# A four-layer decoder trunk on one core: the gate products of the RG-LRU blocks behind the block's last chunk, and that chunk's tanh and multiplication ahead of the gates' activations

## The chip, the cores and the metric

The kernel runs on one core of one Trainium2 chip. The metric is the device time of one execution in microseconds. Before the change it is 3280.51 us, the median of three runs (3278.51 to 3281.19).

## The reference

A trunk of four layers works on a prompt of 1024 positions and on 8 sample rows, which share the weights; x has 1024 columns. Each layer is `x + W_out(mixer(RMSNorm(x)) * silu(gate))`. The mixers are retention, differential attention, RG-LRU and retention again. The change touches only the RG-LRU layer, the third. Its core, cut to what matters:

```
xb, g = split(h @ w_in, 2)                       # 1536 columns each
xconv = conv_b + sum(xc[:, k:k+T] * conv_w[k] for k in range(4))
r = sigmoid(xblk @ wa + ba)                      # 12 blocks of 128 x 128
i = sigmoid(xblk @ wx + bx)
log_a = -8 * r * softplus(-lam);  a = exp(log_a)
b = sqrt(-expm1(2 * log_a)) * (i * xconv)
hs[t] = a[t] * hs[t-1] + b[t]                    # scan over the positions
out = (hs * silu(g)) @ w_out
```

## The kernel before

Everything is fp32. The activations lie transposed, with 128 columns of the model on the partitions and T = 1032 positions (1024 + 8) along the free axis, cut into three chunks of 384, 384 and 264 positions. A projection is done in units: one unit is 128 output columns, so 8 tiles of 128 x 128 weights, and one unit is three chunks. To multiply fp32 by way of a cheaper format, each operand is split into a high and a low part, and every product is three matmuls (high x high, L285; high x low, L286; low x high, L287), so 24 matmuls a chunk. The high part of a unit's weights is made by ScalarE in two halves (`split_hi`, L232), the low part by GpSimd in two halves (`split_lo`, L241); TensorE waits in `unit_chunk` for the low half that it needs. The raw weights come by DMA issued by SyncE (`load_w`, L224).

Two PSUM banks take the chunks in turn: chunk c of unit j goes to bank (j + c) mod 2. A chunk can start when the chunk two before it has been evicted (semaphore `unit_ev`). The two units of a block have the banks 0 1 0 and 1 0 1.

The RG-LRU layer has 12 blocks of 128 columns, numbered n = 0 to 11. Block n has two units: u0 (the convolution's input) and u1 (the silu gate g). The orders are written out by hand, one per engine, and each engine works strictly through its own:

- TensorE (`lru_pe`): the chunks u0c0, u0c1, u0c2, u1c0, u1c1, then the gate products of r and i (six products, L1860, into six other banks, after a wait for the convolution), then u1c2, then the next block. The six products appear as up to twelve matmuls in the trace.
- ScalarE (`lru_act`): `split_hi` of the block's own u1, the three copies of u0 out of PSUM (L1893), `split_hi` of the next block's u0, the tanh of u1c0 and of u1c1 (`g_tanh`, L1882), then `gates_act`: six tanh of the gates (L1910), exp (L1914) and tanh (L1915, which releases VectorE), the tanh of u1c2, and the square root (L1919, with a load of its function table). A wait for the eviction of u1c2 ends the block.
- VectorE (`lru_dve`): the convolution (L1962 to L1979), the multiplication that evicts u1c0 and that of u1c1 (`g_mul`, L1989), then `states`: three operations on a whole block (L2004 to L2006), the multiplication that evicts u1c2, a product (L2012), the scan (L2014) and small copies (L2017 to L2019).
- GpSimd (`lru_pool`): for each block `split_lo` of its u1, `split_lo` of the next block's u0, then the block's product h * g (L2041), which waits for the scan. So the `split_lo` of block n+1's u1 stands behind the product of block n.
- SyncE (`lru_sp`): the store of the product, the gates' weights of block n+2 and the raw weights, in that order.

Block 0 and the last block differ. Block 0's u0 is done at the end of the layer before, and the gates' activations and the states of block 11 are done later, inside the output projection that follows (`tail`), which on TensorE begins straight after block 11.

Of the kernel before, what the change touches and what calls it, by code (L numbers as in the profile page):

```python
# [145 lines left out]
def trunk(nc, A, LAYERS=4):  # L146
    ctx = ExitStack()
    with ctx:
# [3 lines left out]
        def sem(name):  # L152
            return ctx.enter_context(nc.semaphore(name))
# [36 lines left out]
        unit_ev = sem("unit_ev")  # L190
# [11 lines left out]
        def ev_val(u, c):  # L202

            return u * NC_ + (c + 1 + CR)

        def ps_val(u, c):

            return u * NC_ + (c + 1 + CR_PS)
# [388 lines left out]
        def prior(n):  # L597
            return n + 1

        def done(n):  # L600
            return n + 2
# [1194 lines left out]
        def lru_at(n):  # L1796
            return (Pos(LU, n, 2), Pos(0, n, 1), Pos(0, n, 2), Pos(0, n, 3), Pos(0, n, 6))
# [48 lines left out]
        def lru_pe(pe):  # L1846
            def block(n, slot, pair, first=False):
                unit, n1, n2, n3, n6 = lru_at(n)
                for s in range(6):
                    if not (first and s < NC_):  # L1850
                        unit_chunk(pe, unit, s // NC_, s % NC_, LF)
                    if s == 4:
                        pe.wait_ge(l_set, 1)
                        pe.wait_ge(l_xc, done(n1.at(0)))
                        pe.wait_ge(l_wl[slot], pair * 32 + 32)
                        pe.wait_ge(l_tg, prior(n6.at(0)))
                        for c in range(NC_):
                            c0, w = CHUNKS[c]
                            for x in range(2):
                                nc.tensor.matmul(bank[2 + 3 * x + c][:, 0:w], wax[:, slot, x, :], xcv[:, c0:c0 + w],  # L1860
                                                 start=True, stop=True).then_inc(l_gt, 1)

            block(0, 0, 0, True)
            block(1, 1, 0)
            for i in range(1, LRU_B // 2):
                block(i * 2, 0, i)
                block(i * 2 + 1, 1, i)
            out_pe(pe, 2, LU + LRU_IN, [(6, 0), (7, KT)], LAST == 2)
# [5 lines left out]
        def lru_act(act):  # L1874
            def block(n, first=False, last=False):
                unit, n1, n2, n3, n6 = lru_at(n)

                def g_tanh(c):
                    c0, w = CHUNKS[c]
                    act.wait_ge(unit_ps, ps_val(unit.at(1), c))  # L1880
                    act.wait_ge(l_pr, prior(n1.at(0)))
                    act.activation(lg[:, c0:c0 + w], unit_bank(1, c)[:, 0:w], ACT.Tanh, scale=0.5).then_inc(l_th, 1)  # L1882

                if not first:
                    split_hi(act, unit, unit, 1)
                act.wait_ge(l_xc, prior(n1.at(0)))
                for c in range(NC_):
                    c0, w = CHUNKS[c]
                    act.wait_ge(unit_ps, ps_val(unit.at(0), c))
                    wp = min(w, SEQ - c0)  # L1890
                    if wp < w:
                        act.activation(xs8, unit_bank(0, c)[:, wp:w], ACT.Copy)
                    act.activation(xpad[:, 3 + c0:3 + c0 + wp], unit_bank(0, c)[:, 0:wp], ACT.Copy).then_inc(unit_ev, 1)  # L1893
                split_hi(act, unit, unit, 2)
                g_tanh(0)
                g_tanh(1)
                if last:
                    g_tanh(2)
                    fill_high(act, FILL_AT[2] + 1, 0)
                    return  # L1900
                gates_act(n, g_tanh)
                act.wait_ge(unit_ev, ev_val(unit.at(1), 2))

            def gates_act(n, g_tanh=None):
                unit, n1, n2, n3, n6 = lru_at(n)
                for c in range(NC_):
                    c0, w = CHUNKS[c]
                    for x in range(2):
                        act.wait_ge(l_gt, n6.at(2 * c + x) + 13)
                        act.activation((gtr, gti)[x][:, c0:c0 + w], bank[2 + 3 * x + c][:, 0:w], ACT.Tanh, scale=0.5,  # L1910
                                       bias=lp[:, LBA + x:LBA + x + 1]).then_inc(l_tg, 1)
                act.wait_ge(l_tg, done(n6.at(5)))
                act.wait_ge(l_h, prior(n1.at(0)))
                act.activation(ga, gtr, ACT.Exp, scale=lp[:, LNY:LNY + 1], bias=lp[:, LNY:LNY + 1])  # L1914
                act.activation(gtr, gtr, ACT.Tanh, scale=lp[:, LY:LY + 1], bias=lp[:, LY:LY + 1]).then_inc(l_at, 1)  # L1915
                if g_tanh is not None:
                    g_tanh(2)
                act.wait_ge(l_m, done(n1.at(0)))
                act.activation(gm, gm, ACT.Sqrt, scale=0.25).then_inc(l_sq, 1)  # L1919

            block(0, True)
            for n in range(1, LRU_B - 1):
                block(n)
            block(LRU_B - 1, last=True)

            def tail(act):
                gates_act(LRU_B - 1)

            def states(act):
                act.wait_ge(l_oev, 1)  # L1930
                act.dma_start(A["lru_cols"], lout.rearrange("p n c -> p (n c)")).then_inc(l_ost, 16)

            out_act(act, 2, LU + LRU_IN, LU + LRU_IN, [(6, 0), (7, KT)], LAST == 2, beside={5: tail, 8: states}, begun=True)
# [23 lines left out]
        def lru_dve(dve, ch):  # L1957
            ch.link(nc.vector.memset(xpad[:, 0:3], 0.0))

            def block(n, last=False):  # L1960
                unit, n1, n2, n3, n6 = lru_at(n)
                ch.link(nc.vector.tensor_copy(lp, lpar[:, bass.ds(n, 1), :].rearrange("p a c -> p (a c)")))  # L1962
                dve.wait_ge(unit_ev, ev_val(unit.at(0), 2))
                dve.wait_ge(l_gt, n6.at(0) + 12)
                cs = lp[:, LC0:LC0 + 24].rearrange("p (b r) -> p b r", r=3)
                oc = lo[:, OCS:OCS + 24].rearrange("p (b r) -> p b r", r=3)
                nc.vector.tensor_copy(lo[:, OC:OC + 3], xpad[:, SEQ:SEQ + 3])
                nc.vector.tensor_copy(oc[:, :, 0:2], cs[:, :, 1:3])
                nc.vector.tensor_copy(oc[:, :, 2], xs8)
                for k in range(4):  # L1970
                    tap = lp[:, LW + k:LW + k + 1]
                    src_s = cs[:, :, k] if k < 3 else xs8
                    if k == 0:
                        nc.vector.tensor_scalar(xcv[:, SEQ:T], src_s, tap, lp[:, LB:LB + 1], ALU.mult, ALU.add)
                        ins = nc.vector.tensor_scalar(xcv[:, 0:SEQ], xpad[:, 0:SEQ], tap, lp[:, LB:LB + 1], ALU.mult,
                                                      ALU.add)
                    else:
                        nc.vector.scalar_tensor_tensor(xcv[:, SEQ:T], src_s, tap, xcv[:, SEQ:T], ALU.mult, ALU.add)
                        ins = nc.vector.scalar_tensor_tensor(xcv[:, 0:SEQ], xpad[:, k:k + SEQ], tap, xcv[:, 0:SEQ],  # L1979
                                                             ALU.mult, ALU.add)  # L1980
                    if k < 3:
                        ch.link(ins)
                ins.then_inc(l_xc, 1)

                def g_mul(c):
                    c0, w = CHUNKS[c]
                    dve.wait_ge(l_th, done(n3.at(c)))
                    dve.wait_ge(unit_ev, ev_val(unit.at(1), c) - 1)
                    nc.vector.scalar_tensor_tensor(lg[:, c0:c0 + w], lg[:, c0:c0 + w], 1.0,  # L1989
                                                   unit_bank(1, c)[:, 0:w], ALU.add, ALU.mult).then_inc(unit_ev, 1)  # L1990

                g_mul(0)
                g_mul(1)
                if last:
                    stage_dve(dve, stage_of(2), FILL_AT[2] + 1, 0, 0.5, 0)
                    g_mul(2)
                    stage_dve(dve, stage_of(2), FILL_AT[2] + 1, 0, 0.5, 1)
                    return
                states(n, g_mul)

            def states(n, g_mul=None):
                unit, n1, n2, n3, n6 = lru_at(n)
                dve.wait_ge(l_at, done(n1.at(0)))
                ch.link(nc.vector.tensor_tensor(gm, ga, ga, ALU.mult))  # L2004
                nc.vector.scalar_tensor_tensor(gm, gm, 1.0, gtr, ALU.add, ALU.mult).then_inc(l_m, 1)
                ch.link(nc.vector.scalar_tensor_tensor(gti, gti, 1.0, xcv, ALU.add, ALU.mult))  # L2006
                if g_mul is not None:
                    g_mul(2)
                dve.wait_ge(l_sq, done(n1.at(0)))
                dve.wait_ge(l_pr, prior(n1.at(0)))  # L2010
                nc.vector.tensor_tensor(tmp_s, ga[:, SEQ:T], lp[:, LH0:LH0 + NS], ALU.mult)
# [156 lines left out]
```

## Time and profile before

| what | value |
|---|---|
| median of three runs | 3280.51 us (3278.51 to 3281.19) |
| the profiled execution's own time | 3279.73 us |
| its span, first to last instruction | 3277.9 us |
| mean granted TensorE clock | 0.983 of full speed |
| PE busy | 3150.1 us, 96% |
| DVE busy | 1359.8 us, 41% |
| ACT busy | 1197.6 us, 37% |
| POOL busy | 560.3 us, 17% |

PE is TensorE's matmuls, PEld its weight loads, DVE VectorE, ACT ScalarE, POOL GpSimd, SP SyncE. The busy time of PE has modelled ends and says little on how near PE is to its limit; the distance between the starts of two matmuls says more. A row of the timeline gives the start, the duration, the engine, the line of the code and the operation, how many instructions are merged into it, and in square brackets how long the engine had been idle and who released it. "arena" is the name of the one buffer in which all tiles of the blocks lie.

### The profile page before, as it was taken

The page shows a single profiled execution, that of the slowest core. Times are in us where ns is not written, and L with a number is a line of the kernel's source. Part 1 is how long each engine was busy: PE and PEld are TensorE (multiplying, and loading weights), DVE is VectorE, ACT ScalarE, POOL GpSimd, SP SyncE. Part 2 cuts the span into 40 slices and gives each one's busy share as a digit, 9 for nine tenths or more (in the row PEclk, how much of TensorE's full clock was granted, in tenths as well). Part 3 has the DMA queues.
Part 4 walks back from the last instruction along what each step waited for, and adds up shares of the span by engine and source line. Part 5 has one row for each costly group of instructions (what it writes and reads, how often), then busy time and mean ns, then how long its engine had stood idle before and what let it go on. Part 6 is the DMA issues. An engine that isn't in the chain of part 4 may idle for free.

```text
span 3277.9 us, 50860 instructions
## 1 busy us (share of the span) xinstructions
PE 3150.1 (96%) x19786; PEld 2806.0 (86%) x19786; DVE 1359.8 (41%) x3416; ACT 1197.6 (37%) x2501; POOL 560.3 (17%) x432
## 2 busy tenths in 40 slices
PE   6999999999998999999979899989899999999999
PEld 5979798887997888888859899979797979898799
DVE  3241513226344444444445677753524151322631
ACT  3232323223234555554543555532323232322421
POOL 1112021110211111011101222322111211111021
PEclk8999999999999999999989999989999999999999
DMA  5848586676323444444453122232144242424632
GB/s 168 251 151 248 167 241 195 205 247 202 128 60 115 142 139 149 149 142 142 149 185 93 34 63 64 63 108 60 44 128 125 86 149 89 145 83 157 218 126 81
DMA packets 529297, 450.24 MB, mean 137 GB/s; under 512 B 24802, under 2 KB 464098, under 8 KB 529058
## 3 DMA queue, kind: packets, MB, share of 16 engines
q1 hardware_dynamic: 422978, 325.24, 32.0%
q10 hardware_dynamic: 106080, 121.74, 10.9%
q8 instruction: 159, 2.61, 0.3%
q14 instruction: 80, 0.66, 0.1%
HBM read 348.05 MB, written 165.97 MB: 157 GB/s over the span
## 4 chain that ended last, share of the span: by engine, by line
PE 85%; DVE 7%; ACT 3%; issue 2%; DMA 2%; SPq 0%; POOL 0%; ACTq 0%; DVEq 0%
PE psum L285 21%; PE psum L286 21%; PE psum L287 21%; PE psum L918 3%; PE psum L914 3%; PE psum L1321 2%; PE psum L1348 2%; DVE Hl L325 2%; PE psum L910 2%; DVE hraw L369 2%; PE psum L893 1%; PE psum L1337 1%; DVE hraw L419 1%; PE psum L1860 1%; PE psum L1391 1%
## 5 line engine op out<-in xcount | busy, mean ns | idle before, releaser
L285 PE MATMUL psum<-Hh,Wh 128*128 128x384 f32 (+1 forms) x4896 | 1634.7, 334 | 84.7 <-DVE Hl L325 27.3
L286 PE MATMUL psum<-Hl,Wh 128*128 128x384 f32 (+1 forms) x4896 | 1575.8, 322 | 0.0
L287 PE MATMUL psum<-Hh,Wl 128*128 128x384 f32 (+1 forms) x4896 | 1575.2, 322 | 0.0
L285 PEld LDWEIGHTS psum<-Hh,Wh 128*128 128x128 f32 x4896 | 931.9, 190 | 137.5 <-issue 50.6
L241 POOL TENSOR_TENSOR Wl<-wraw,Wh 128x512 fp32r<-128x512 f32 (+1 forms) x416 | 531.7, 1299 | 2521.0 <-ACT Wh L232 2519.9
L286 PEld LDWEIGHTS psum<-Hl,Wh 128*128 128x128 f32 x4896 | 933.0, 191 | 6.2 <-issue 0.3
L287 PEld LDWEIGHTS psum<-Hh,Wl 128*128 128x128 f32 x4896 | 930.7, 190 | 0.0
L232 ACT ACTIVATE Wh<-wraw 128x512 fp32r<-128x512 f32 (+1 forms) x416 | 235.3, 616 | 266.6 <-PE psum L287 150.4
L427 DVE TENSOR_TENSOR xT<-psum,xT 128x384 f32<-128x384 f32 x168 | 86.3, 514 | 293.2 <-PE psum L287 292.5
L318 ACT ACTIVATE Hh<-hraw 128x384 fp32r<-128x384 f32 (+1 forms) x252 | 116.5, 489 | 145.3 <-DVE hraw L419 74.2
L973 ACT ACTIVATE hraw<-psum 128x384 f32<-128x384 f32 (+1 forms) x96 | 44.0, 458 | 315.3 <-PE psum L287 315.3
L1095 DVE SCALAR_TENSOR_TENSOR arena<-arena 128x512 f32<-128x512 f32 x128 | 102.3, 850 | 110.3 <-ACT arena L1008 110.3
L1059 DVE COPY arena<-psum 128x384 f32<-128x384 f32 (+1 forms) x96 | 48.6, 506 | 211.9 <-PE psum L893 211.9
L1589 ACT ACTIVATE arena<-arena 128x256 f32<-128x256 f32 (+7 forms) x128 | 98.2, 769 | 86.5 <-DVE arena L1654 86.3
L325 DVE TENSOR_TENSOR Hl<-hraw,Hh 128x384 fp32r<-128x384 f32 (+1 forms) x252 | 119.4, 509 | 14.4 <-ACT Hh L318 13.9
L918 PE MATMUL psum<-arena 128*128 128x512 f32 x256 | 120.3, 592 | 0.0
L979 ACT ACTIVATE arena<-psum 128x384 f32<-128x384 f32 (+1 forms) x96 | 44.0, 458 | 208.8 <-PE psum L287 208.8
L1054 DVE TENSOR_SCALAR arena<-psum,arena 128x384 f32<-128x384 f32 (+1 forms) x48 | 27.5, 574 | 211.3 <-PE psum L893 211.3
L575 DVE TENSOR_SCALAR arena<-arena 128x1 f32<-128x1 f32 x72 | 11.1, 154 | 250.2 <-ACT hraw L1003 250.2
L1650 DVE CUSTOM_DVE_ANT_0 arena<-psum,arena 128x256 f32<-128x256 f32 (+7 forms) x128 | 91.9, 754 | 50.0 <-PE psum L1321 48.5
L914 PE MATMUL psum<-arena 128*128 128x512 f32 x224 | 105.3, 592 | 0.0
L918 PEld LDWEIGHTS psum<-arena 128*128 128x128 f32 x256 | 48.6, 190 | 61.2 <-issue 61.2
(200 smaller groups left out, 2864.9 us busy)
## 6 DMA issues: line engine op xcount, KB each, us to landing
wraw<-in_ret_w_in SPq DMA_DIRECT2D x96, 512.0 KB, 4.3
scratch_kc<-in_cache_kt SPq DMA_DIRECT2D x64, 512.0 KB, 6.4
scratch_vc<-in_cache_vt SPq DMA_DIRECT2D x64, 512.0 KB, 6.8
arena<-in_state_ret ACTq DMA_DIRECT2D x64, 512.0 KB, 7.0
out_ret_state_sample<-arena ACTq DMA_DIRECT2D x64, 512.0 KB, 5.1
arena<-scratch_kc SPq DMA_DIRECT2D x64, 512.0 KB, 4.3
arena<-scratch_vc SPq DMA_DIRECT2D x64, 512.0 KB, 4.4
scratch_on<-arena ACTq DMA_DIRECT2D x78, 256.0 KB, 2.4
```

Source lines behind the costliest of these rows:

```text
L232: act.activation(Wh[:, j % 2, x], wraw[:, j % 2, x], ACT.Copy).then_inc(w_hi, 1)
L241: pool.tensor_tensor(Wl[:, j % 2, x], wraw[:, j % 2, x], Wh[:, j % 2, x].bitcast(F32), ALU.subtract)\
L285: nc.tensor.matmul(out, hi, xh, start=(k == 0), stop=False)
L286: nc.tensor.matmul(out, hi, xl, start=False, stop=False)
L287: last = nc.tensor.matmul(out, lo, xh, start=False, stop=(k == kt - 1))
L318: act.activation(Hh[:, k, c0:c0 + w], hraw[:, n % HR, 0:w], ACT.Copy).then_inc(h_hi, 1)
L325: nc.vector.tensor_tensor(Hl[:, k, c0:c0 + w], hraw[:, n % HR, 0:w], Hh[:, k, c0:c0 + w].bitcast(F32), ALU.subtract).then_inc(h_lo, 1)
L914: last = nc.tensor.matmul(OB[:, :], qdT[:, r % 2, x, :], St[:, x, :], start=False, stop=(x == 1))
L918: last = nc.tensor.matmul(sbk[:, :], ktok[:, r, x * P:(x + 1) * P], vtok[:, r, :], start=True, stop=True)
L1095: last = nc.vector.scalar_tensor_tensor(sring[:, b % 4, x, :], vbr[:, b % 4, :], kT[:, x, SEQ + b:SEQ + b + 1], sring[:, b % 4, x, :], ALU ...
L1589: act.activation(x, x, ACT.Exp, bias=nm2[:, s % 2, m:m + 1], accum_out=(l8[:, s:s + 1], l1[:, s % 2:s % 2 + 1])[m]).then_inc(d_ex, 1)
L1650: nc.vector.tensor_tensor_reduce(out=(S0[t % 3], S1[t % 2])[m][:, 0:W], in0=SSC[m][:, 0:W], in1=strip[:, SEQ - W:SEQ], scale=1.0, scalar=- ...
```

## The change

TensorE does the gate products behind all six chunks of the block (after u1c2) and no longer between u1c1 and u1c2. ScalarE does the tanh of u1c2 ahead of the gates' activations; the wait for its eviction at the end of the block goes. VectorE does the multiplication that evicts u1c2 right behind that of u1c1, ahead of the wait for the gates' activations. No instruction is added or taken away otherwise, and the GpSimd and SyncE programs stay as they are. The last block and the tail change in the same way on TensorE.

```diff
@@ lru_pe, block
                     if not (first and s < NC_):
                         unit_chunk(pe, unit, s // NC_, s % NC_, LF)
-                    if s == 4:
+                    if s == 5:
                         pe.wait_ge(l_set, 1)
                         pe.wait_ge(l_xc, done(n1.at(0)))
@@ lru_act, block and gates_act
                 g_tanh(0)
                 g_tanh(1)
+                g_tanh(2)
                 if last:
-                    g_tanh(2)
                     fill_high(act, FILL_AT[2] + 1, 0)
                     return
-                gates_act(n, g_tanh)
-                act.wait_ge(unit_ev, ev_val(unit.at(1), 2))
-
-            def gates_act(n, g_tanh=None):
+                gates_act(n)
+
+            def gates_act(n):
...
-                if g_tanh is not None:
-                    g_tanh(2)
                 act.wait_ge(l_m, done(n1.at(0)))
@@ lru_dve, block and states
-                states(n, g_mul)
-
-            def states(n, g_mul=None):
+                g_mul(2)
+                states(n)
+
+            def states(n):
...
-                if g_mul is not None:
-                    g_mul(2)
                 dve.wait_ge(l_sq, done(n1.at(0)))
```

## Rows read from the trace of the kernel before

**Rows 1.** The page: busy time and share of the engines; the chain that ended last

```profile
PE 3150.1 (96%) x19786; PEld 2806.0 (86%) x19786; DVE 1359.8 (41%) x3416; ACT 1197.6 (37%) x2501; POOL 560.3 (17%) x432
...
PE 85%; DVE 7%; ACT 3%; issue 2%; DMA 2%; SPq 0%; POOL 0%; ACTq 0%; DVEq 0%
```

**Rows 2.** Windows, gates of block 0 to block 10: length, each engine's busy us, clock, DMA

```profile
1851.81:2120.17 268.36, 266.33 (x1561) 249.06 (x1561) 193.57 (x251) 141.46 (x220) 80.80 (x50) 1.00 0.22 65
```

**Rows 3.** Timeline of PE: gates of block 0; of block 4 and what follows; of block 5

```profile
1851.81 0.56 PE L1860 MATMUL psum<-arena 128*128 128x384 f32 x1
...
1959.13 3.64 PE L1860 MATMUL psum<-arena 128*128 128x384 f32 x12
...
1962.41 0.48 PE L285 MATMUL psum<-Hh,Wh 128*128 128x264 f32 x1
...
1965.51 0.34 PE L285 MATMUL psum<-Hh,Wh 128*128 128x384 f32 x1
...
1970.01 0.41 PE L285 MATMUL psum<-Hh,Wh 128*128 128x384 f32 x1
...
1977.33 0.41 PE L285 MATMUL psum<-Hh,Wh 128*128 128x384 f32 x1
...
1986.25 0.56 PE L1860 MATMUL psum<-arena 128*128 128x384 f32 x1 [0.28 <-issue]
```

**Rows 4.** Timeline of GpSimd in blocks 4 and 5: the product, then the split of u1

```profile
1973.57 2.41 POOL L2041 TENSOR_TENSOR arena<-arena 128x1032 f32<-128x1032 f32 x1 [14.14 <-DVE arena L2014]
1975.94 2.52 POOL L241 TENSOR_TENSOR Wl<-wraw,Wh 128x512 fp32r<-128x512 f32 x2
```

**Rows 5.** Timeline of ScalarE in blocks 4 and 5

```profile
1964.48 1.24 ACT L1915 ACTIVATE arena<-arena 128x1032 f32<-128x1032 f32 x1
...
1968.29 1.07 ACT L1919 ACTIVATE arena<-arena 128x1032 f32<-128x1032 f32 x1 [0.89 <-DVE arena L2005]
...
1981.82 1.16 ACT L232 ACTIVATE Wh<-wraw 128x512 fp32r<-128x512 f32 x2 [3.97 <-DMA wraw<-in_lru_w_in]
...
1984.29 0.49 ACT L1882 ACTIVATE arena<-psum 128x384 f32<-128x384 f32 x1
```

**Rows 6.** Timeline of VectorE: g_mul(0) of block 0; block 4's states; block 5's convolution's end

```profile
1851.62 0.55 DVE L1989 SCALAR_TENSOR_TENSOR arena<-arena,psum 128x384 f32<-128x384 f32 x1
...
1965.75 1.24 DVE L2004 TENSOR_TENSOR arena<-arena 128x1032 f32<-128x1032 f32 x1 [5.35 <-ACT arena L1915]
...
1969.44 0.43 DVE L1989 SCALAR_TENSOR_TENSOR arena<-arena,psum 128x264 f32<-128x264 f32 x1
...
1983.77 2.38 DVE L1979 SCALAR_TENSOR_TENSOR arena<-arena 128x1024 f32<-128x1024 f32 x1
```

**Rows 7.** Timeline of PE elsewhere in the kernel: the first matmul after an idle stretch

```profile
799.02 0.66 PE L285 MATMUL psum<-Hh,Wh 128*128 128x384 f32 x1 [2.65 <-DVE Hl L325]
...
989.86 0.45 PE L285 MATMUL psum<-Hh,Wh 128*128 128x384 f32 x1 [1.78 <-POOL Wl L241]
...
2321.24 0.59 PE L285 MATMUL psum<-Hh,Wh 128*128 128x264 f32 x1 [2.90 <-DVE xT L427]
```

**Rows 8.** Windows behind these, and behind rows 9's 2154.86, columns as in rows 2

```profile
799.02:802.07 3.05, 3.05 (x9) 2.87 (x10) 3.05 (x7) 1.31 (x4) 0.00 (x0) 0.50 0.86 267
2321.24:2324.50 3.26, 3.14 (x9) 2.23 (x9) 2.66 (x6) 1.55 (x3) 0.00 (x0) 0.50 0.00 0
989.86:993.00 3.14, 3.14 (x18) 3.14 (x19) 2.65 (x3) 1.50 (x4) 2.96 (x3) 1.00 0.02 0
2154.86:2160.05 5.19, 5.19 (x23) 5.19 (x24) 1.32 (x4) 0.00 (x0) 0.00 (x0) 0.50 0.33 101
```

**Rows 9.** Timeline around u1c2 of the last block: ScalarE, then PE

```profile
2151.17 1.15 ACT L232 ACTIVATE Wh<-wraw 128x512 fp32r<-128x512 f32 x2 [12.26 <-DMA wraw<-in_lru_w_out]
...
2154.86 0.56 PE L285 MATMUL psum<-Hh,Wh 128*128 128x264 f32 x1 [4.34 <-DVE arena L1989]
...
2168.46 0.44 PE L285 MATMUL psum<-Hh,Wh 128*128 128x384 f32 x1 [0.23 <-POOL Wl L241]
```

## The prediction

> **What bounds the kernel now.** I read the busy times and the chain of waits first. TensorE is busy for 96% of the span and carries 85% of the chain [rows 1]: the reader is to see that only what holds up TensorE costs time, and that 1.9 of 3.3 ms lie outside the layer that changes. Then the timeline of TensorE in the RG-LRU blocks. The gates of block 0 start at 1851.81, those of block 10 268.36 us later [rows 2, 3], so a block takes 26.84 us, at a granted clock of 1.00.
>
> Inside a block I count from the start of its gate products, called G (1959.13 for block 4). The rest of [rows 3] gives: u1c2 at G+3.28, the next block's u0c0 at G+6.38, its u0c1 at G+10.88, its u1c0 at G+18.20, its gates at G+27.12. A 264-wide chunk takes some 2.95 us behind dense work and 3.10 behind the gates; of u0c0's 4.50 us, 4.19 are work (24 matmuls at 0.175 us) and 0.3 a wait for the eviction of u1c2. That is little slack for gain. What the change does to the order is best seen on the other engines, which are 37% and 41% busy over the kernel but are chained to each other in a block:
>
> - ScalarE ends the tanh that releases VectorE at 1965.72 = G+6.6; VectorE's g_mul(2) is at 1969.44 and costs its queue 0.34 (the next instruction starts at 1969.78). The square root ends at 1969.36, before g_mul(2) starts, so without g_mul(2) the next step could start there [rows 5, 6].
> - The scan releases GpSimd's product at 1973.57 = G+14.44. The product takes 2.41 us, and only then comes the low part of the next u1's weights at 1975.94, 2.52 us in two halves, so the first half is there at G+18.07. TensorE starts u1c0 at G+18.20 [rows 3, 4]. So TensorE arrives today just as the weights do. That is the row that decides.
> - The last step of the next block's convolution ends at 1986.15 = G+27.02, and its gates start 0.1 later, at 1986.25 [rows 3, 6]. In other blocks (ten between G+24.8 and G+27.06) it is up to 2.2 us earlier, by how the next weights' split falls beside it. So VectorE is near its limit too.
>
> **The change part by part.**
>
> *Removed waits.* u1c2 is evicted before the next u0c1 wants its bank: the 0.3 us wait goes. ScalarE no longer waits for that eviction (done at 1969.87), so its split of u1 starts some 0.5 us earlier, at the end of the square root. Both help only something that the next step wants.
>
> *u1c2 ahead of the gates.* TensorE does the same work in a block, but measured from the gates it now has one chunk less before the next u1c0. From G: gates 3.28 (as to u1c2 now), u0c0 4.19 + 0.2 for its first matmul, to G+7.67; u0c1 4.19, to 11.86; u0c2 wants the copy of u0c0 out of its bank, which follows the split of u1 on ScalarE (sqrt end G+10.23, split 1.1, copy 0.5: 11.9), so it starts at 12.0 and ends at 15.0.
>
> *The weights of u1c0.* The path from G over the gates' tanh, states and scan to the product is the same but for 0.34 us of g_mul(2), which now runs in VectorE's idle time ahead of it (5.35 us of waiting before L2004 [rows 6]; ScalarE's tanh, under 0.49 us, likewise fits in before the first gate product is done). Product at G+14.10, first half of the split done at 14.44 + 2.41 + 1.22 - 0.34 = G+17.73, u1c0 at G+17.86. TensorE now stands idle from G+15.0 to G+17.86: 2.85 us from start to start, in every block from 1 to 10. Behind the late product are queued the splits of u1 and of the next u0, and behind its store SyncE's loads; they keep their distances to it and are wanted later than now, so they add nothing.
>
> *What the idle does to the clock.* After an idle stretch of 2.65 us the clock is 0.50 for the next 3.05 us, that is 1.2 instead of 2.4 GHz; the 3.26 us that followed 2.90 us of idle are alike, while after 1.78 us of idle it stayed at 1.00 [rows 7, 8]. All three come behind dense matmuls, as ours would; my 2.85 from start to start would stand as 2.65 of idle in such a row. At 0.50 a matmul of 384 takes 0.32 us and not 0.175: 3.3 us at that level hold 10 of u1c0's 24, which costs 10 x 0.145 = 1.5, with the slow first one 1.6. I take that value, which both rows of such a length show; the other end is nothing. The Trainium skill (TensorE: Matmul & The Clock Gate, section "Why this matters for your kernels") warns only of idle gaps longer than this one between bursts; by it the clock would hold and the time would be the first rival's. The rows speak against it.
>
> *u1c0, u1c1, u1c2.* u1c0 ends at 17.86 + 4.2 + 1.6 = 23.66, u1c1 at 27.85. u1c2 needs u1c0 evicted by g_mul(0), which stands behind the convolution on VectorE and had the gates' 3.3 us as cover until now. The convolution keeps its distance to the scan, so it ends at G+24.5 to 26.7 (0.34 less than now), mean 25.6; the tanh of u1c0 ends at 1984.78 = G+25.65 now, 25.3 then [rows 5]; g_mul(0) takes 0.55 [rows 6] and TensorE 0.14 after it: u1c2 from G+26.4 to 27.4. That is hidden behind 27.85, by 0.45 us at worst. u1c2 takes 2.95, and the gates start at G+30.85.
>
> A block then takes 30.85 in place of 26.84: +4.0 us, ten times from block 0's gates to block 10's: +40.1.
>
> *The two ends.* Block 0: u1c1 is done at 1851.81, g_mul(0) ends at 1852.17 [rows 3, 6], so u1c2 starts at 1852.3 and the gates 3.05 later, at 1855.35: G moves by +3.55, of which 3.1 is u1c2 done earlier. Block 11: its u1c2 waits for g_mul(0) and that for a load of the output projection's weights, whose split is at 2151.17; u1c2 starts at 2154.86 = G+34.69 of block 10 [rows 3, 9]. That load hangs on the store of block 10's product, 0.34 earlier by G. TensorE is idle longer there, and the gates, hidden in that idle now, come behind u1c2 (3.3 us). But behind u1c2 TensorE waits today for fills and for the split at 2168.46, together some 3 us (the last part in [rows 9]), and the gates take that place. I take 0 for them; if not covered, up to +3.3.
>
> Sum: 40.1 + 3.55 - 0.34 = +43.3. Against the profiled execution's 3279.73 (span 3277.9 and 1.8 around it) that is 3323.0; this execution is 0.8 below the median of the runs, so 3323.8 for the median. Forecast: 3323.5 us, 1.3% slower.
>
> **The rivals.**
>
> *The clock holds.* Idle 2.85 us in each block and nothing behind it. Then u1c1 is done at G+26.3, and g_mul(0) decides in some three blocks of ten (27.35) while the others go at 26.4; mean 26.65, gates at G+29.65, +2.8 a block. 28.1 + 3.2: 3311.8. For it: after 1.78 us the clock held. Against: the rows of 2.65 and 2.90. Mixed blocks lie between, near 3318.
>
> *The clock stays low longer.* Behind the idle stretch of 4.34 us [rows 9] it stayed at half for 5.19 us [rows 8]. So long a fall would cost (5.19 - 3.3) / 2 = 0.9 more in each block, or the exposed gates of the last block: 3327 to 3333. For it: nothing but that one longer stretch.
>
> *The other side: the weights are there in time.* If the split of u1 ran ahead of the product, or the gates' chain to the scan took 3 us less, TensorE would find its weights at G+15.0. With VectorE's convolution likewise early, only the removed waits would count: 0.3 us in eleven blocks and some 0.4 in the three where the gates wait for the convolution (block 5 in [rows 3]), 4.5 in all: 3276. It decides from a first half at G+15.0; it is at G+17.7, and GpSimd's order is not touched. Even with it, g_mul(0) stands between convolution and u1c2. Hardly possible.
>
> *Nothing changes*, because the extra idle is taken up by the wait of the last block: that wait hangs on the product of block 10, so it moves along. I see no place that gives 30 us back.
>
> **How the numbers follow.** Clock falls in nearly all blocks: 0.60. Clock holds or falls in some: 0.25. Low longer, or the end exposed: 0.10. Weights in time: 0.02. No change: 0.03. Each of the first three is slower by much more than the 0.2% (6.6 us) that a measurement of this kernel can tell from no change: slower 0.95, same 0.03, faster 0.02. The range takes in the clock that holds, 3308, and the long one, 3333.
>
> **What would show it.** Starts of L1860 in the middle blocks 30.9 us apart; before u1c0 (24 rows after u0c2) an idle of some 2.65 us released by GpSimd's L241; then a granted clock of 0.50 for about 3 us; no idle before u1c2; the product at G+14.1; no 0.3 us before u0c1. I am wrong on the clock if the starts are 29.7 apart with an idle before u1c2 released by L1989, and wrong on the mechanism if they are under 28.

## The result and the profile after

Over four runs of each, the changed kernel takes 3320.26 us (3318.76 to 3321.81) and the kernel before 3279.51 us. The ratio is 1.0125, with a 95% interval of 1.0113 to 1.0137: 1.2% slower, some 41 us. The forecast was 3323.5 us, in a range of 3308 to 3333.

The page of the changed kernel, busy times and the chain that ended last, answers to [rows 1]:

```profile
PE 3161.5 (95%) x19786; PEld 2820.9 (85%) x19786; DVE 1367.0 (41%) x3416; ACT 1196.5 (36%) x2501; POOL 557.8 (17%) x432
...
PE 86%; DVE 7%; issue 3%; ACT 2%; DMA 1%; SPq 0%; POOL 0%; ACTq 0%; DVEq 0%
```

No engine has more instructions; the span is longer, 3319.1 us, and the share of "issue" in the chain has gone from 2% to 3%. The windows of the changed kernel answer to [rows 2, 8]: from the gates of block 0 to those of block 10, and 3.2 us that begin 0.59 us behind the start of one u1c0 (length, each engine's busy us, clock, DMA):

```profile
1855.55:2162.94 307.39, 279.02 (x1562) 264.84 (x1561) 199.67 (x250) 140.39 (x220) 78.35 (x50) 0.94 0.19 56
1966.15:1969.34 3.19, 3.19 (x11) 3.19 (x11) 3.12 (x8) 0.00 (x0) 0.54 (x1) 0.50 0.84 244
```

Ten blocks take 307.39 us in place of 268.36, so 30.74 each, and the mean clock in them is 0.94 in place of 1.00. Inside a block the timeline of TensorE answers to [rows 3]; the gates of block 3, then u1c0 of block 4, then its gates:

```profile
1947.76 0.48 PE L1860 MATMUL psum<-arena 128*128 128x384 f32 x1
...
1965.56 0.41 PE L285 MATMUL psum<-Hh,Wh 128*128 128x384 f32 x1 [2.84 <-issue]
...
1978.50 0.81 PE L1860 MATMUL psum<-arena 128*128 128x384 f32 x2
```

With G = 1947.76, TensorE idles 2.84 us and starts u1c0 at G+17.80; the eleven idle stretches of blocks 1 to 11 are all 2.84 us long. In blocks 1 to 10 there is none before u0c1 and none before u1c2. The profile puts the stretch down to "issue". That GpSimd ends it is seen in its own timeline, which answers to [rows 4]:

```profile
1961.87 2.37 POOL L2037 TENSOR_TENSOR arena<-arena 128x1032 f32<-128x1032 f32 x1 [18.23 <-DVE arena L2010]
1964.19 1.26 POOL L241 TENSOR_TENSOR Wl<-wraw,Wh 128x512 fp32r<-128x512 f32 x1
```

The first half of the split ends at 1965.45, and u1c0 starts 0.11 later. ScalarE and VectorE, in the same block, answer to [rows 5, 6]: the split of the next u0, which waits for its load, and g_mul(0) behind the tanh. ScalarE:

```profile
1970.28 1.16 ACT L232 ACTIVATE Wh<-wraw 128x512 fp32r<-128x512 f32 x2 [7.07 <-DMA wraw<-in_lru_w_in]
```

VectorE:

```profile
1973.27 0.55 DVE L1986 SCALAR_TENSOR_TENSOR arena<-arena,psum 128x384 f32<-128x384 f32 x1 [1.12 <-ACT arena L1882]
```

g_mul(0) ends at 1973.82 = G+26.06, and u1c2 starts only at 1975.59 = G+27.83: it is hidden. In blocks 1 to 10 it ends between G+25.9 and G+27.1. The last block answers to [rows 9]:

```profile
2196.92 0.56 PE L285 MATMUL psum<-Hh,Wh 128*128 128x264 f32 x1 [6.00 <-DVE arena L1986]
...
2210.19 0.44 PE L285 MATMUL psum<-Hh,Wh 128*128 128x384 f32 x1 [0.23 <-POOL Wl L241]
```

The idle before u1c2 is 6.00 us, where it was 4.34. From u1c2 to the matmul that waits for the split are 13.27 us, before 13.60, although the gate products now lie in between. Two idle stretches of 1.57 and 0.94 us that lay there before are gone, and the clock is low for 4.75 us behind the start of u1c2 in place of 5.88.

### The profile page after: what moved, and what is told of

Its sections match the earlier page's. It is cut to its first block, busy times and chain, and to the rows that moved or that the text cites. A ratio compares the mean times of both kernels' runs of the same rounds, so it can differ in the third digit from the quotient of the medians.

```text
span 3319.1 us, 50860 instructions
## 1 busy us (share of the span) xinstructions
PE 3161.5 (95%) x19786; PEld 2820.9 (85%) x19786; DVE 1367.0 (41%) x3416; ACT 1196.5 (36%) x2501; POOL 557.8 (17%) x432
## 4 chain that ended last, share of the span: by engine, by line
PE 86%; DVE 7%; issue 3%; ACT 2%; DMA 1%; SPq 0%; POOL 0%; ACTq 0%; DVEq 0%
PE psum L285 22%; PE psum L286 21%; PE psum L287 21%; PE psum L918 3%; PE psum L914 3%; PE psum L1321 2%; PE psum L1348 2%; DVE Hl L325 2%; PE psum L910 2%; DVE hraw L369 2%; PE psum L893 1%; PE psum L1860 1%; PE psum L1337 1%; DVE hraw L419 1%; PE psum L1391 1%
## 5 line engine op out<-in xcount | busy, mean ns | idle before, releaser
L241 POOL TENSOR_TENSOR Wl<-wraw,Wh 128x512 fp32r<-128x512 f32 (+1 forms) x416 | 529.7, 1295 | 2520.6 <-ACT Wh L232 2519.5
```

Of the source, the lines that this page charges most:

```text
L241: pool.tensor_tensor(Wl[:, j % 2, x], wraw[:, j % 2, x], Wh[:, j % 2, x].bitcast(F32), ALU.subtract)\
```

## The experiments

Each kernel was timed against the unchanged one on the same chip. The unchanged kernel's own runs spread from 3276.6 to 3285.1 us in the first set and from 3275.4 to 3286.2 in the second, and what lies ahead of the blocks moves as well: the last idle stretch before the gates of block 0 that is over 5 us long ends anywhere between 1835.5 and 1844.9 us, with the same code ahead of it in all nine profiles. So the distance between the gates of block 0 and of block 10 (268.36 us unchanged, 307.39 changed) says more on the blocks than the total.

**TensorE kept busy while it waits** (in the changed kernel).

```diff
                 for s in range(6):
+                    if s == NC_ and not first:
+                        pe.wait_ge(l_tg, prior(n6.at(0)))
+                        for w in (384, 384, 384, 384, 128):
+                            nc.tensor.matmul(bank[2][:, 0:w], ident[:, :], xT[:, 0, 0:w], start=True, stop=True)
```

> The changed kernel, with five plain fp32 products (4 x 384 and 1 x 128 columns of x by the identity, into a free bank, results unused) on TensorE between u0c2 and u1c0 of blocks 1 to 11. They fill the 2.84 us in which TensorE waits there for the low half of u1's weights; nothing else moves. Theory (1.4 of the 3.9 us a block are the clock that falls to half behind that idle stretch): the granted clock stays at 1.00 in the blocks, the starts of the gates are some 29.4 us apart in place of 30.74 (29.3 from TensorE, up to 29.9 where g_mul(0) decides), so 3305 to 3308. Rival (the clock costs nothing here, the period is set by VectorE's chain): 30.7 apart, 3320. Rival (the added products delay u1c0): over 31.

Measured: 3314.41 us, ratio to the unchanged kernel 1.01 (1.0084 to 1.0117). The window of its ten blocks, columns as before:

```profile
1859.61:2156.36 296.75, 293.00 (x1662) 266.60 (x1661) 198.02 (x250) 140.50 (x220) 79.50 (x50) 1.00 0.20 58
```

One u1c2 in its timeline of TensorE:

```profile
1975.31 0.36 PE L285 MATMUL psum<-Hh,Wh 128*128 128x264 f32 x1 [0.65 <-DVE arena L1990]
```

The clock is 1.00 again and a block takes 29.68 us, 1.06 less than with the idle stretch. The fall of the clock does cost time, and the first rival falls. In four of the ten blocks g_mul(0) is in time, and there the gates are 29.22 to 29.23 us apart, 1.5 less than 30.74: that is the price of the clock. The mean gains less because in four of ten blocks g_mul(0) is now late, by 0.65 to 0.77 us, as here. The total lies over 6 us above the range expected: 2.8 of them come from these blocks, and block 0's gates start 4.06 us later than in the profile of the changed kernel, in code that is the same.

**The split of u1 ahead of the product on GpSimd** (in the changed kernel).

```diff
-            block(0, (1,))
-            for n in range(1, LRU_B - 1):
-                block(n, (0, 1))
-            for j in range(2):
-                split_lo(pool, Pos(LU, LRU_B - 1, 2), j + 1)
+            split_lo(pool, Pos(LU, 0, 2), 2)
+            for n in range(0, LRU_B - 1):
+                split_lo(pool, Pos(LU, n + 1, 2), 1)
+                product(n)
+                split_lo(pool, Pos(LU, n + 1, 2), 2)
```

> The changed kernel, with GpSimd doing the low split of the next block's u1 ahead of the block's product h*g instead of behind it. Theory (the idle before u1c0 is the split queued behind the product): the split runs at G+11.3 to 13.8, the product keeps its place at G+14.3, the idle before u1c0 goes. What is late next is g_mul(0), which stands behind the convolution and the tanh of u1c0; that tanh stands behind the split of the next u0, which waits for its load: u1c2 at G+25.9 and the gates 28.8 us apart if the clock holds, some 29.5 to 30.3 if it falls behind the new idle of 2.4 us. 3301 to 3316. Rival (the product is delayed by the split in front of it and nothing is won): 30.7 and 3320. Rival (the split was the only bound): 26.5 to 27 and under 3285.

Measured: 3352.58 us, ratio 1.022 (1.0201 to 1.024); ten blocks take 335.97 us. That is worse than every theory said. The timelines in one block; GpSimd, the split of u1:

```profile
1930.85 5.27 POOL L241 TENSOR_TENSOR Wl<-wraw,Wh 128x512 fp32r<-128x512 f32 x2 [16.79 <-ACT Wh L232]
```

VectorE, an operation on 8 elements ahead of the scan:

```profile
1931.68 1.14 DVE L2009 TENSOR_TENSOR arena<-arena 128x8 f32<-128x8 f32 x1
```

ScalarE, the split of the next u0, and what it waited for:

```profile
1944.77 1.15 ACT L232 ACTIVATE Wh<-wraw 128x512 fp32r<-128x512 f32 x2 [9.29 <-DMA wraw<-in_lru_w_in]
```

TensorE, u1c2:

```profile
1948.46 0.56 PE L285 MATMUL psum<-Hh,Wh 128*128 128x264 f32 x1 [5.06 <-DVE arena L1986]
```

The idle before u1c0 is gone, as the theory said. But the split now runs beside VectorE's product and scan, which read two arrays, and takes 5.27 us in place of 2.52 [rows 4]; a VectorE operation on 8 elements is held for 1.14 us meanwhile (0.17 in the changed kernel). The scan ends at G+15.1 in place of 14.0, and the product waits for the split in front of it: it starts 2.3 us later (G+16.4 in place of 14.1), and with it the store, the loads behind it on SyncE, the split of u0, the tanh of u1c0 and g_mul(0): 5.06 us of idle before u1c2, with a low clock behind. The Trainium skill (SBUF — State Buffer, section "SBUF: two separate sides") says that VectorE, when it reads two SBUF inputs, and GpSimd take turns on one pair of ports for a whole instruction each; these rows agree with it.

**The same, and the loads ahead of the store on SyncE.**

```diff
...
+            weights(1)
+            for n in range(0, LRU_B - 1):
+                if n + 2 < LRU_B:
+                    weights(n + 2)
+                store_states(sp, n)
+                if n + 2 < LRU_B:
+                    gates(sp, n + 2, n % 2)
...
```

> As the kernel before it in this set, and SyncE also issues the raw weights of block n+2 ahead of the store of block n's product instead of behind it. Theory (with the weights there early, the tanh of u1c0 follows u1c0 itself, and g_mul(0) only waits for the convolution, which ends near G+23): u1c2 follows u1c1 with little or no idle, the gates 26.4 to 27.0 us apart, 3276 to 3284, that is the time of the unchanged kernel. Rival (the convolution behind the scan, the late copies and GpSimd's operations still ends at G+25 or later): 28 to 29 apart, 3295 to 3305.

Measured: 3339.68 us, ratio 1.0177 (1.016 to 1.0194); ten blocks take 320.92 us. Before u1c2:

```profile
1949.29 0.56 PE L285 MATMUL psum<-Hh,Wh 128*128 128x264 f32 x1 [3.81 <-DVE arena L1980]
```

ScalarE's tanh is early now, but the convolution ends only at G+26.6, because GpSimd's operations follow each other closely and VectorE's small copies stand still beside each: copies of 3 and 8 elements ahead of the convolution take 1.20 and 1.27 us, in the kernel before this one 0.17. The idle before u1c2 is 3.8 us in all ten blocks and a low clock follows it: 32.1 us a block. The theory falls. The rival (28 to 29 us a block) is right in its mechanism but too low in its size: the convolution ends 1.6 us behind the G+25 at which its range begins, and it left the clock out.

**TensorE's half of the change alone** (in the unchanged kernel).

```diff
-                    if s == 4:
+                    if s == 5:
                         pe.wait_ge(l_set, 1)
```

> The unchanged kernel with TensorE's half of the change alone: the gate products stand behind u1c2, while the tanh and the multiplication of u1c2 stay behind the gates' activations. Theory (the whole loss lies in TensorE's order; moving the tanh and the multiplication ahead wins 0.34 us a block at most): the wait moves from u1c0 to u0c1, whose bank is not free until G+10.9, with 3.1 us of idle there and the same fall of the clock; gates 30.9 to 31.1 us apart, 3321 to 3325. Rival (the loss comes from the tanh and the multiplication moved ahead of the gates' activations): near the unchanged kernel, 3280.

Measured: 3335.42 us, ratio 1.0161 (1.0144 to 1.0178); ten blocks take 318.77 us. Before u0c1 and before the next u1c2:

```profile
1968.95 0.41 PE L285 MATMUL psum<-Hh,Wh 128*128 128x384 f32 x1 [3.03 <-DVE arena L1989]
...
1986.65 0.36 PE L285 MATMUL psum<-Hh,Wh 128*128 128x264 f32 x1 [0.41 <-DVE arena L1989]
```

The idle lies where the theory put it. A block takes 31.9 us and not 31: g_mul(0) adds 0.4, and in every third block the clock stays low for some 6 us behind the start of u0c1 and not 3.4. These ten blocks account for 8 to 10 of the 10 us by which the total lies above the expected range. So the tanh and multiplication moved ahead are worth 1.1 us a block once TensorE's order is changed, more than my 0.34.

**ScalarE's and VectorE's half alone** (in the changed kernel, so that TensorE has its old order).

```diff
-                    if s == 5:
+                    if s == 4:
                         pe.wait_ge(l_set, 1)
```

> The unchanged order on TensorE (gate products between u1c1 and u1c2) with the other half of the change alone: tanh and multiplication of u1c2 ahead of the gates' activations. Theory (they then wait for u1c2, which ends 3 us behind the gate products, with the gates' activations queued behind): VectorE is released at G+12.6 in place of 6.6, the split's first half comes at G+23.8 and TensorE idles 5.6 us before u1c0, the clock falls behind it; gates 33.5 to 35 us apart, 3350 to 3365. So this half alone is worse than both together, and TensorE's half alone likewise (3335 against 3320): neither half carries the loss by itself. Rival (this half is harmless or wins its 0.34 us a block): 3277 to 3281.

Measured: 3344.65 us, ratio 1.019 (1.0175 to 1.0206); ten blocks take 325.97 us, 32.6 each. Worse than both halves together, as expected, so that each half alone costs more than the whole change. But it is below the range that I gave: TensorE does not idle 5.6 us in one place but in two, which together are 3.6 to 5.2 us. The first stretch is before u0c2, the second before u1c0, in block 4 and, last, in a later block:

```profile
1970.71 0.36 PE L285 MATMUL psum<-Hh,Wh 128*128 128x264 f32 x1 [2.27 <-ACT arena L1893]
...
1976.73 0.65 PE L285 MATMUL psum<-Hh,Wh 128*128 128x384 f32 x1 [2.88 <-issue]
...
2076.81 0.41 PE L285 MATMUL psum<-Hh,Wh 128*128 128x384 f32 x1 [2.90 <-issue]
```

**The product shortened** (in the changed kernel). The product h * g is done on 8 of the 1032 positions and left out on the others.

```diff
-                pool.tensor_tensor(pb, hb, lg, ALU.mult).then_inc(l_pr, 1)
+                pool.tensor_tensor(pb[:, 0:8], hb[:, 0:8], lg[:, 0:8], ALU.mult).then_inc(l_pr, 1)
```

> The changed kernel, with GpSimd's product h*g of each block done on 8 of the 1032 positions only (the rest is left out), which takes its 2.4 us out of the chain between the scan and the split of u1's weights. Nothing else moves. Theory (the idle before u1c0 is the product plus the split behind the scan): the first half of the split is there at G+15.6 in place of 17.7, the idle before u1c0 falls from 2.84 us to about 0.7, the clock stays at 1.00, the loads come 2.3 us earlier and with them the tanh of u1c0, the copies on VectorE are held up once less; u1c2 at G+24.1 to 24.6 and the gates 27.0 to 27.6 us apart: 3281 to 3290. Rival (VectorE's chain from the scan over the convolution to g_mul(0) sets the period whatever GpSimd does, as in the two kernels that reordered the split): an idle stretch of over 1 us before u1c2 released by g_mul, 29 us or more apart, 3300 or more.

Measured: 3289.46 us, ratio 1.0027 (1.0015 to 1.0039). The window of its ten blocks:

```profile
1852.34:2133.20 280.86, 265.88 (x1562) 248.79 (x1561) 188.04 (x250) 140.37 (x220) 53.08 (x50) 1.00 0.21 62
```

The waits before one u1c0 and before its u1c2, in the timeline of TensorE:

```profile
1980.28 0.41 PE L285 MATMUL psum<-Hh,Wh 128*128 128x384 f32 x1 [0.69 <-issue]
...
1989.75 0.36 PE L285 MATMUL psum<-Hh,Wh 128*128 128x264 f32 x1 [0.81 <-DVE arena L1986]
```

The idle before u1c0 is 0.69 us and the clock is 1.00, as expected. A block takes 28.09 us, 0.5 more than the range expected and under the rival's 29: in all ten blocks an idle stretch of 0.52 to 0.99 us is left before u1c2. In nine of them g_mul(0) follows the convolution at once, which ends at G+24.5 to 24.7. So 2.65 of the 3.90 us that a block lost hang on these 2.2 us of GpSimd: roughly 2.15 of idle and 1.5 of clock, less the 0.8 that g_mul(0) now takes back. The rest, 1.25, is about the 0.69 left and the mean of 0.81 before u1c2, less the wait of 0.3 before u0c1 that the change removes. VectorE's chain is thus not the bound of the changed kernel but the next one, at some 28.1 us a block. Weights that came earlier still would not move g_mul(0), so by these rows the changed order stays slower than the old one; no run with the weights fully in time and nothing else moved shows it.

**A version that beats both** (in the unchanged kernel).

```diff
                     if more or x == 0:
                         weights(n + (x + 1))
+                        if not more:
+                            load_w(sp, Pos(LU + LRU_IN), 0, w_block(wout, 0, KT, 0))
                         store_states(sp, n + x)
...
-            out_sp(sp, 2, wout, LU + LRU_IN, LU + LRU_IN, [(6, 0), (7, KT)], None, late_wait=lru_stage_wait)
+            out_sp(sp, 2, wout, LU + LRU_IN, LU + LRU_IN, [(6, 0), (7, KT)], None, loaded=1, late_wait=lru_stage_wait)
```

> A version to beat both: the unchanged order in the blocks, and the first weights of the output projection are loaded by SyncE ahead of the store of block 10's product, not behind the stage loads of the projection. Theory: the tanh of u1c0 and u1c1 in block 11 no longer stand behind a split that waits for this load, so the idle of 4.34 us before the last u1c2 and the low clock behind it go: 4.3 + 24 x 0.1 = 6.7 us less, 3273 to 3275, 0.2% faster. Rival (the idle only moves to the fills of the projection's first chunk, which wait for their stage loads): within 1 us of the unchanged kernel.

Measured: 3273.52 us against 3281.45, ratio 0.9978 (0.9968 to 0.9988), faster by 0.2%, as expected. From the gates of block 11 to the projection's first chunk:

```profile
2147.32 3.71 PE L1862 MATMUL psum<-arena 128*128 128x384 f32 x12 [0.45 <-issue]
...
2155.53 0.41 PE L285 MATMUL psum<-Hh,Wh 128*128 128x384 f32 x1 [1.57 <-DVE Hl L325]
```

That is 8.21 us, where the unchanged kernel takes 15.18 (2146.87 to 2162.05): the idle of 4.34 us and the low clock behind it [rows 8, 9] are gone, and the wait for the fills kept its length, so it moved along. The rival falls.

## Why the prediction was right

The step that decided was the one on GpSimd, and it came out within 0.1 us: u1c0 starts at G+17.80 (predicted 17.86), behind the first half of the split, with 2.84 us of idle (predicted 2.65 as the profile counts it). The sign in the profile was another than I had named: the stretch is put down to "issue" and not to L241, and only GpSimd's own rows show the releaser. That the product is what makes the split late was shown by shortening it.

The clock fell in all eleven blocks, not at the start of u1c0 but 0.59 us behind it in block 4 (1966.15), for 3.4 us. From u1c0 to the gates are 12.94 us, where the unchanged kernel's pieces give 8.48 for the two chunks and 3.0 for u1c2: 1.46 for the clock (predicted 1.6). Keeping TensorE busy brought the clock back, and the block without the fall then took 29.68 us, where the rival of the clock that holds had summed 29.65.

g_mul(0) was hidden behind u1c1, as said. In the kernels with one of the two bounds eased, it is what was late next, by 0.2 to 0.8 us in five of ten blocks where TensorE was kept busy, and by 0.5 to 1.0 us in all ten with the product shortened.

Term by term: ten blocks +39.03 (predicted 40.1); block 0's gates at 1855.55 in place of 1851.81, of which 0.47 is there before the blocks start (the first idle stretch ends at 1838.39, before at 1837.92), so +3.27 (3.55); from block 10's gates to block 11's u1c2 33.98 us for 34.69, -0.71 (-0.34; the split that follows the load starts 0.70 earlier by G, and the product's end only 0.38, so the rest arose between the product's store and the landing of the load); the stretch from there to the matmul behind the split, gate products and all, -0.33 (0). Together 41.3, and the two spans differ by 41.2; the 0.47 ahead of the blocks is given back behind them.

The weakest step was the clock, and there luck had a part. I took it from two rows where it fell and one where it held, and on the length of the idle alone. The kernel with ScalarE's and VectorE's half alone shows that the length does not settle it: behind 2.88 us of idle the clock fell, behind 2.90 it held (below). The trace of the kernel before could have shown it already: it has a second idle stretch of 1.78 us, before 1819.19, behind which the clock fell (below), beside the one of [rows 7] behind which it held. Nor do all three rows come behind equally dense work: in the 10 us ahead of the idle stretch before 2321.24 TensorE was busy for only 7.6. In the changed kernel the clock fell each time, in eleven blocks of equal length; the fall moves from 0.65 us behind the start of u1c0 in block 1 to 0.45 in block 11, so the loop and the falls keep almost the same step. Why it always fell is not settled. Had it held, the time would have come near the first rival's 3311.8 us: inside the range, but not for the forecast's reason.

One reading in passing was wrong and carried nothing: the layer that changes has its weights loaded between 1785 and 2296 us, so some 2.7 of the 3.3 ms lie outside it, not 1.9.

## What to carry to other kernels

When work is moved behind other work on the busiest engine, count again from the moved piece: what is released by it (here weights, by way of three engines) can be late by almost as much as the piece moved back (here 2.84 us of idle for gates of 3.28), even if the engine does the same sum of work. A loop of waits over several engines that is as long as the period has no slack, though each of them has idle time: in the ten blocks before the change VectorE was busy for 72%, ScalarE for 53% and GpSimd for 30% [rows 2]. Put the loads of the next stage ahead of what they do not depend on: one load of 0.5 MB behind a store, and behind the stage loads that follow it, cost 7 us at the seam.

## What the runs showed of the hardware that was not expected

Clock and idle, in the kernel with ScalarE's and VectorE's half alone; the windows behind the two idle stretches of 2.88 and 2.90 us whose rows stand above:

```profile
1976.73:1980.30 3.57, 3.57 (x12) 3.57 (x13) 3.53 (x7) 0.00 (x0) 1.13 (x1) 0.52 0.85 257
...
2076.81:2080.00 3.19, 3.19 (x18) 3.19 (x19) 3.15 (x7) 0.00 (x0) 1.15 (x1) 1.00 0.89 268
```

Two stretches of almost the same length, both behind dense matmuls and a shorter stretch of 2.27 us: behind the one the clock is at 1.2 GHz, behind the other at 2.4. In the same kernel it also fell behind the shorter stretch in five of eleven blocks.

One place of the program, ahead of the blocks, tells it more plainly. The kernel before and the changed kernel run the same code up to there, and each idles 1.78 us. The kernel before, timeline and window:

```profile
1819.19 0.53 PE L285 MATMUL psum<-Hh,Wh 128*128 128x384 f32 x1 [1.78 <-POOL Wl L241]
...
1819.40:1822.81 3.41, 3.41 (x12) 3.41 (x12) 3.13 (x3) 1.76 (x4) 3.23 (x3) 0.50 0.30 88
```

The changed kernel:

```profile
1819.64 0.44 PE L285 MATMUL psum<-Hh,Wh 128*128 128x384 f32 x1 [1.78 <-POOL Wl L241]
...
1819.64:1823.00 3.36, 3.36 (x19) 3.36 (x20) 2.87 (x3) 1.69 (x5) 3.18 (x3) 1.00 0.21 63
```

In the one execution the clock fell 0.2 us behind the idle, in the other it held. In these traces idle of 1.8 to 2.9 us on TensorE is a risk and not a rule, and the price of one fall of 3.4 us was 1.5 us.

GpSimd and VectorE: a split of 2.5 us took 5.27 us beside VectorE's operations with two inputs, and VectorE's copies of 3 to 41 elements took 1.1 to 2.4 us beside GpSimd. When GpSimd works matters as much as how long: the two kernels with the split first differ only in SyncE's order, and VectorE's convolution, with the same instructions, ends at G+24.5 in the one and at G+26.6 in the other.
